# Large SBUF tiles of a one-core transformer block placed at multiples of 512 bytes instead of 128

### What does this kernel compute?

```python
h = rms_norm(x, norm_mix_pre)
qa, ka, va, qd, kd, vd = split(h @ w_in)              # rotary positions on q and k
out_a = swa_sink_attention(qa, ka, va, swa_sinks)      # window of two chunks of 64, with sinks
out_b = diff_attention(qd, kd, vd, lam, diff_subln)    # two softmax maps a head, A1 - lam * A2
x = x + rms_norm(concat(out_a, out_b) @ w_out, norm_mix_post)
h = rms_norm(x, norm_ffn_pre)
f = (silu(h @ w_gate) * (h @ w_up)) @ w_down
return x + rms_norm(f, norm_ffn_post)
```

### What does the change do?

`Memory.sb` computes `size`, the number of elements that a tile has in a partition. Tiles with 2048 elements or more are now aligned to 512 bytes; those of 128 to 2047 elements stay at 128 and smaller ones at 32. A float32 tile of 2048 elements takes 8 KB of each partition. No shape, no instruction, no order of allocation and no synchronization is changed.

```diff
         size = 1
         for n in shape[1:]:
             size *= n
-        align = 128 if size >= 128 else 32
+        align = 512 if size >= 2048 else 128 if size >= 128 else 32
         return self.ctx.enter_context(self.nc.sbuf_tensor(f"{self.phase}_{name}", shape, dt, align_bytes=align))
```

### Where does the old version spend its time?

How to read it: one execution, slowest core, us unless ns; L and a number is a source line. 1 busy time by engine, 2 the same in 40 slices (tenths; PEclk the granted TensorE clock), 3 DMA queues, 4 the chain that set the end, 5 groups by cost and what they waited for, 6 DMA issues and landing times.

```text
span 2758.1 us, 38624 instructions
## 1 busy us (share of the span) xinstructions
PE 2565.8 (93%) x12588; PEld 2133.2 (77%) x12588; DVE 1268.0 (46%) x2315; ACT 1081.4 (39%) x2326; POOL 679.1 (25%) x827
## 2 busy tenths in 40 slices
PE   7999979996888887996999999999999999999997
PEld 5888867875776775885888888888888888888886
DVE  5676765556887885333222224222242222332223
ACT  5555553334666664333444223332222222233221
POOL 1333222223655654442111003110021110111101
PEclk9999989997999998998999999999999999999998
DMA  5111123434323214766333425334253343433332
GB/s 168 41 52 52 52 69 115 134 115 137 93 65 87 82 36 149 252 211 217 100 96 99 155 82 170 97 99 157 73 179 95 99 154 97 145 106 99 97 93 84
DMA packets 190193, 310.52 MB, mean 113 GB/s; under 512 B 15600, under 2 KB 119024, under 8 KB 190064
## 3 DMA queue, kind: packets, MB, share of 16 engines
q1 hardware_dynamic: 186608, 296.42, 34.3%
q0 software_dynamic: 3456, 12.58, 1.4%
HBM read 246.03 MB, written 62.91 MB: 112 GB/s over the span
## 4 chain that ended last, share of the span: by engine, by line
PE 52%; DVE 0%; issue 0%; DMA 0%; ACT 0%; POOL 0%; ACTq 0%; DVEq 0%; POOLq 0%
PE ff_psum L1967 35%; PE ff_psum L1997 17%; DMA ff_w_raw<-in_w_gate_dram 0%; DVE ff_y L1921 0%; DVE ff_y L1953 0%; DVE ff_y L1913 0%; ACT ff_junk L1865 0%; DVE ff_w_lo L1899 0%; ACT ff_w_hi L1892 0%; POOL ff_rstd L166 0%; ACTq L1745 0%; POOL ff_rstd L1823 0%; POOL ff_rstd L164 0%; ACTq L1848 0%; ACTq L1755 0%
## 5 line engine op out<-in xcount | busy, mean ns | idle before, releaser
L1967 PE MATMUL ff_psum<-h_hl,ff_w_hi 128*128 128x512 f32 x2816 | 868.5, 390 | 18.7 <-DVE ff_w_lo L1899 14.1
L1899 DVE TENSOR_TENSOR ff_w_lo<-ff_w_raw,ff_w_hi 128x1024 fp32r<-128x1024 f32 x264 | 332.0, 1259 | 987.6 <-ACT ff_w_hi L1849 976.0
L1967 PEld LDWEIGHTS ff_psum<-h_hl,ff_w_hi 128*128 128x128 f32 x2816 | 529.0, 188 | 130.2 <-DVE ff_w_lo L1899 14.5
L1849 ACT ACTIVATE ff_w_hi<-ff_w_raw 128x1024 fp32r<-128x1024 f32 x263 | 278.1, 1060 | 844.3 <-PE ff_psum L1967 501.7
L1967 PE MATMUL ff_psum<-h_hl,ff_w_lo 128*128 128x512 f32 x1408 | 548.2, 389 | 0.0
L1967 PEld LDWEIGHTS ff_psum<-h_hl,ff_w_lo 128*128 128x128 f32 x1408 | 264.6, 188 | 55.1
L1814 POOL TENSOR_TENSOR ff_g_lo<-ff_gated,ff_g_hi 128x512 f32 x88 | 113.4, 1289 | 761.2 <-ACT ff_g_hi L1856 760.9
L1997 PE MATMUL ff_psum<-ff_w_hi,ff_g_hi 128*128 128x512 f32 x704 | 273.9, 389 | 0.0
L1997 PE MATMUL ff_psum<-ff_w_lo,ff_g_hi 128*128 128x512 f32 x704 | 273.9, 389 | 0.0
L1997 PE MATMUL ff_psum<-ff_w_hi,ff_g_lo 128*128 128x512 f32 x704 | 273.9, 389 | 0.0
L1222 ACT ACTIVATE da_probs<-da_psum,da_bias 128x512 f32<-128x512 f32 (+3 forms) x320 | 195.9, 621 | 73.2 <-DVE da_bias L1274 60.6
(11 more groups left out here) (192 smaller groups left out, 4160.2 us busy)
## 6 DMA issues: line engine op xcount, KB each, us to landing
ff_w_raw<-in_w_gate_dram SPq DMA_DIRECT2D x88, 512.0 KB, 3.6
ff_w_raw<-in_w_up_dram SPq DMA_DIRECT2D x88, 512.0 KB, 3.6
ff_w_raw<-in_w_down_dram SPq DMA_DIRECT2D x88, 512.0 KB, 3.6
pp_x<-in_x_dram SPq DMA_DIRECT2D x32, 512.0 KB, 4.9
h_s<-op_ht SPq DMA_DIRECT2D x16, 1024.0 KB, 5.5
h_hl<-h_s SPq DMA_DIRECT2D x3, 4096.0 KB, 14.3
pp_w_raw<-in_w_in_dram SPq DMA_DIRECT2D x32, 256.0 KB, 4.5
k_s<-pp_dk_hl SPq DMA_DIRECT2D x16, 512.0 KB, 4.0
```

Source lines behind the costliest of these rows:

```text
L1849: act.activation(w_hi[:, slot, :], w_raw[:, slot, :], ACT.Copy).then_inc(w_hi_done, 1)
L1899: dve.tensor_tensor(w_lo[:, slot, :], w_raw[:, slot, :], w_hi[:, slot, :].bitcast(F32), ALU.subtract)\
L1967: last = pe.matmul(ps[:, u, :], w[:, u, at], h_hl[:, c, a, :], start=(c == 0 and n == 0), stop=(c == KC - 1 and n == 2))
```

### How long did it take before?

| | |
|---|---|
| median of 3 runs | 2753.3 us (2751.56 to 2755.87) |
| profiled execution | 2759.62 us, its span 2758.1 us |
| TensorE matmul, busy | 2565.8 us (93%) |
| VectorE, ScalarE, GpSimd, busy | 1268.0, 1081.4, 679.1 us |
| mean granted TensorE clock | 0.972 of full speed |

### Did it help?

The edit cost 0.64% of the run time.

The kernel after takes 2771.14 us (median of 5 runs, 2770.36 to 2775.21), against 2754.31 us for the kernel before in the same comparison (5 runs, 2751.56 to 2758.17). The ratio is 1.0064, with a 95% interval of 1.005 to 1.0079: slower by about 17 us. The profiled execution after took 2770.86 us, its span 2769.3 us.

The account below looks back on a forecast made before the run. The prediction took TensorE alone to bound the feed-forward part, 1468 of 2758 us. Its effects summed to 0 us, leaving 2753.3, so it forecast 2753 us, between 2746 and 2760, with a chance of 0.74 within 0.2%.

Parts of the forecast that it names:

- That TensorE alone bounds the feed-forward part: Feed-forward part, 1468 of 2758 us: TensorE alone, busy for 1438.86 us, sets the end.
- its other half: Feed-forward part: any effect on VectorE, ScalarE or DMA is covered by TensorE.
- That up and down products run at the same interval before the change, and that this gives no sign that a tile's place matters: Feed-forward part: up products at 227.0 ns, down products at 226.7, so no sign that tile placement enters the interval.
- The premise that tiles move by less than 512 bytes: Whole kernel: the change only moves tiles by less than 512 bytes, with no instruction, wait or byte added or removed.
- That the granted clock explains the longer matmuls of the projection: Projection: matmuls of 407 ns against 389 follow from clocks of 0.95 against 0.99, giving 405; tiles' places need not matter.
- The way to a slower time: Differential attention: operands at the same offset hinder each other by 2%, adding about 8 us, to 2761 us; slower given 0.13.
- The way to a faster one: Matmuls: interval depends on the offset, 5 ns from each of 6336, 32 us, to 2722 us; faster by over 0.2% given 0.13.
- The sum of 0 us: Whole kernel: the change's effects add up to 0 us, so 2753.3 us stays.

### Why the prediction of no change was wrong

**The cause.** A matmul streams one tile through TensorE and has another loaded as weights. The up products of the feed-forward part (those with w_gate and w_up) stream h_hl and load the weight slots w_hi and w_lo; the down products (with w_down) stream these slots and load g_hi and g_lo. Two tiles are called in step here when their starts have the same remainder modulo 256 bytes. The kernel is slower because the change took the two tiles of the up products out of step. Before, h_hl and the weight slots both started 128 bytes past a multiple of 512; the change moved the slots to the multiple itself, while h_hl, which is not made by the helper, stayed. Each of the 4224 up products then followed the one before it in 232.6 ns instead of 226.7 (means from start to start at the full clock), and the four feed-forward blocks got 25.5 us longer. With h_hl moved to a multiple of 512 too, and nothing else, the interval was 226.7 ns again and the kernel took 2747.91 us, 0.28% less than before. With the old alignment, and only the tiles behind h_hl shifted by 384 bytes, the kernel took 2780.49 us, 24.9 more than before; shifted by 256 bytes it took 2756.6, the same as before within the spread.

**The part that went the other way.** In the projection the streamed weights lay 128 bytes off the loaded activations, and the change put the two in step. With the new alignment in the projection alone the kernel took 2750.19 us, 7.8 us less than the kernel before, which took 2757.98 in the same comparison. The loss of 25.5 us in the up products less this gain of 7.8 is 17.7 us; measured were 16.8 between the medians. In the two profiled executions alone the difference is only 11.2 us, as the one after also lost less to the lower granted clock ahead of the feed-forward part (125.2 us of it at 1.2 GHz, against 136.8): the differential attention was 4 us shorter in that trace, with intervals of the matmuls at the full clock that had not changed.

**That TensorE alone bounds the feed-forward part** was right (after the change it is busy for 1464.45 of the 1493 us there), and nothing in the runs speaks against its other half, that effects on other engines would be covered. It is also why the loss shows in full: nothing stands between a longer matmul and the end.

**That up and down products run at the same interval before the change, and that this gives no sign that a tile's place matters: this step failed.** The argument was that the down products stream a tile which the diff moves and the up products one which it does not. But it looked for the effect in the place of one tile, and before the change both kinds of product had their two tiles in step. The equal intervals were two samples of the same case. With the change the 1056 up products of the second block went from 239.68 to 245.65 us, while its 528 down products, which stayed in step, stayed at 119.7. The premise that tiles move by less than 512 bytes was wrong as well (in the projection xt_hi and xt_lo moved by 1024), but what counted was the remainder and not how far a tile moved. The right question to the diff was which tile it leaves where it is, and with which of the moved tiles an instruction uses it together. When the weight slots were moved by 384 bytes in the kernel before, and h_hl, g_hi and g_lo were not, the down products went to 233.4 ns as well, and the kernel to 2796.61 us.

**That the granted clock explains the longer matmuls of the projection: this failed in part**, and here lay the sign that was missed. The prediction multiplied the 389 ns of the feed-forward matmul by the ratio of the two mean clocks, 0.99 to 0.95, and got 405 where the projection had 407. The mean of a group mixes stretches at both levels of the clock, 1.2 and 2.4 GHz, and that the product met the 407 so closely was chance: in the kernel after, with the projection's tiles in step and the mean clock there still 0.95, the same group has 400 ns. So some 7 of the 18 ns came from the tiles' places. A stretch at the full clock tells the two apart. The timeline of TensorE before, in the projection (start us, us, engine, line, operation):

```profile
267.84 0.39 PE L805 MATMUL pp_psum<-pp_wa_lo,pp_xt_hi 128*128 128x512 f32 x1
...
270.86 0.39 PE L805 MATMUL pp_psum<-pp_wa_hi,pp_xt_lo 128*128 128x512 f32 x1
```

and the window around it, with the granted clock behind the five engines:

```profile
267.80:270.90 3.10, 3.10 (x15) 2.49 (x14) 0.42 (x1) 0.21 (x2) 0.52 (x1) 1.00 0.01 1
```

Between these two starts lie 13 intervals: 3.02 us, 232.3 ns each, at the full clock, where the down products of the feed-forward part had 226.7. The timeline of the same stage in the kernel after:

```profile
263.13 0.39 PE L805 MATMUL pp_psum<-pp_wa_hi,pp_xt_lo 128*128 128x512 f32 x1
...
265.17 0.39 PE L805 MATMUL pp_psum<-pp_wa_hi,pp_xt_lo 128*128 128x512 f32 x1
```

and a window that holds these starts:

```profile
263.00:266.00 3.00, 3.00 (x18) 2.57 (x17) 0.40 (x1) 0.00 (x0) 0.00 (x0) 1.00 0.00 0
```

Here, at the full clock too, 9 intervals take 2.04 us, 226.7 ns each. So the kernel before already held the same matmul at two intervals, 6 ns apart, and the layout of its tiles was what differed.

**The way to a slower time that the prediction named**, operands at equal offsets that hinder each other in the differential attention, did not come: the change shifted all tiles of that stage by the same 384 bytes, and it was not longer (415 us from its first matmul to the end of its last, 419 before). What slowed the matmuls was unequal offsets, modulo 256 bytes, of two tiles that TensorE itself reads. **The way to a faster one**, an interval that depends on the offset, with 5 ns of each matmul, had the mechanism and nearly the size (5.9 ns). It had the sign of one stage only: the change took the distance away in the projection and made one in the part with the most matmuls.

**The sum of 0 us** put the effect of the tiles' places at nothing; the runs showed 25.5 us lost on the one side and 7.8 won on the other.

### What carries over to other kernels?

Where TensorE streams one tile and loads weights from another at the same time, give the two starts the same remainder modulo 256 bytes; 64 and 128 off cost 6 to 7 ns of 227 for each matmul of 512 columns of rounded float32 (float32r) here; other types were not measured, and matmuls of 256 columns gained nothing. An alignment that is raised for some tiles only, here all but the one made outside the helper, can cost time. The lower alignment did not ensure equal remainders either: before the change they were equal in the feed-forward part and not in the projection. With h_hl too at a multiple of 512, like the other large tiles, the kernel took 2747.91 us, 0.28% less than before the change. Compare matmuls by the interval between their starts in stretches at one clock, not by the mean duration of a group: a few ns then show a layout that costs time.

### What did the runs show of the hardware that was not expected?

TensorE's two reads of SBUF, the stream and the load of weights, are not free of each other in these runs, as the interval depends on where the two tiles start relative to each other: 226.7 ns between matmuls of the feed-forward part at distances of 0 and 256 bytes, 232.6 to 233.3 at 64, 128 and 384. The Trainium skill, in "SBUF — State Buffer", section "Who interferes with whom", gives TensorE two independent read ports and says that TensorE never waits on anyone. The measurement differs from this as far as its own two reads go, and decides; as for the other engines the trace agrees with the page: in the kernel after, 326 intervals of up products in which no other engine and no DMA packet was active have a mean of 232.7 ns, and all at the full clock one of 232.6.

The slow intervals are not all alike. In the kernel before, 4181 of 4220 intervals of up products are 226 or 227 ns; in the kernel after 4205 of 4220 lie in two clusters, 227 to 234 and 236 to 242. The matmuls of 256 columns in the projection (L805) did not gain: 118.7 ns from start to start at the full clock before, 119.9 after. What in the chip makes the collision can't be seen from these traces, and stays open.
